# A hybrid decoder trunk on one core: expert weight halves kept in six slots each, the low ones in place of the raw units, and the result row read and stored later

## The chip, the core and the metric

One core of a Trainium2 chip. The metric is device microseconds of one execution. Before the change: 1559.73 us, the median of 3 runs (1559.48 to 1559.91). The profiled execution is another one, of 1559.23 us.

## What is computed

Two pre-norm residual layers over 256 tokens of width 1024. Each adds a mixer (an SSD branch and stick-breaking attention) and a cross attention, and then a feed-forward block: layer 0 a dense SwiGLU, layer 1 the top two of eight SwiGLU experts. Only the experts are touched by the change:

```python
def swiglu(u, w_gate, w_up, w_down):
    return (jax.nn.silu(u @ w_gate) * (u @ w_up)) @ w_down
...
    for e in range(N_EXPERTS):
        out = out + combine[..., e:e + 1] * swiglu(u, w_gate[e], w_up[e], w_down[e])
```

with inner width 2816. A final RMSNorm gives the output. All is fp32.

## The kernel before, in words

**Units.** The weights are cut into units of 128 x 2048 fp32 (1 MiB) that stand in HBM in the order of use. A unit goes through three engines. SyncE (SP) loads it into a slot of `raw`; ScalarE (ACT) writes a rounded copy, the high half `whi`; VectorE (DVE) writes raw minus high, the low half `wlo`. TensorE (PE) then makes each product of three: high by high, high by low, low by high (function `three`, lines 1773 to 1775), and counts `unit_used` when it has read a unit.

**Experts.** Their units begin at number MOE0. Experts are worked through in pairs, two experts of 11 chunks each; a pair is 22 chunks and 66 units, and the data used need four pairs, 264 units. A chunk takes 256 of the 2816 inner columns. Chunk c of a pair has two gate-and-up units (PE line 1773 with operand `xn_r`) and one down unit (operand `hT_hi`). In step c PE works on unit 3c+2 (first half of the gate and up of chunk c+1), turns the activations of chunk c by two transposes (line 2375), works on 3c+3 (the other half) and then on 3c+4, the down unit of chunk c. "Unit 37" below is number 37 within its pair.

**Buffers.** For the experts `raw_e` has 6 slots, `whi` and `wlo` have 3 each (HL). SP loads unit u when `lo_made` says that the low half of unit u-6 is made (line 394). ACT makes the high half of unit u when PE has used unit u-3 (`split_e`, lines 983 to 990); DVE follows it (`split_e`, lines 1671 to 1675).

**Order on ACT and DVE.** It is written out by hand, the same for each chunk c: split 3c+2; the SiLU of chunk c (ACT line 1036, which waits for unit 3c) and its product with up (DVE line 1708); split 3c+3; split 3c+4; the high and low half of the turned activations (`hT_out`, ACT line 1003, DVE line 1680). A boundary between two pairs has the gathers of the next pair's tokens (`gathered`), splits 65 to 68 of the old pair, of which 66 to 68 are units 0 to 2 of the next.

**Results.** Each expert's sum over its 11 chunks stands in two PSUM banks. `y_out` (lines 967 to 975) waits until its last down unit is used, reads the banks into `y_f` on ACT (line 971), waits for that itself, and issues the store to `y_rows` from ACT's queue (line 974). It stands after split 3c+3 of chunk 11 and, at the end of a pair, between splits 67 and 68. PE may start the next sum only after that read (`result_read`): ahead of the down unit of chunk 11, and at a boundary ahead of unit 2 of the new pair.

**Router rows.** In the first pair DVE also works out where each token's rows will stand (`rows_of_tokens`, lines 1634 to 1650: 13 small operations), all at chunk 4, between splits 3c+3 and 3c+4. GpSimd gathers those rows in the last pair.

Of the kernel before, what the change touches and what calls it, by code (L numbers as in the profile page):

```python
# [36 lines left out]
P = 128  # L37
# [13 lines left out]
NE = 8  # L51
# [3 lines left out]
RAW_E = 6  # L55
HL = 3
NSEM = 11
EU = 3 * CH
# [3 lines left out]
PAIR_Y = 3 * CH + 2  # L62
assert EU2 % RAW_E == 0
VISITS = 2 * NE
# [68 lines left out]
def trunk(nc, x, mem, units, w_dt, w_router, gains, convw, rows, gain_rows, out):  # L133
    ctx = ExitStack()
    with ctx:
# [20 lines left out]
        raw = sb("raw", [P, RAW, UNIT])  # L156
        raw_e = sb("raw_e", [P, RAW_E, UNIT], over="raw")
        xpad = sb("xpad", [P, CT * (S + CONV - 1)])
        zs = sb("zs", [P, NT, 512])
# [3 lines left out]
        whi = sb("whi", [P, HL, UNIT], F32R)  # L163
        wlo = sb("wlo", [P, HL, UNIT], F32R)

        u_both = sb("u_both", [P, 2, KD, S], F32R)
# [209 lines left out]
        def raw_at(u):  # L376
            return (raw if u < MOE0 else raw_e)[:, slot_of(u), :]

        block = ctx.enter_context(nc.Block())


        @block.sync
        def _(sp):
# [3 lines left out]
            def load_experts(first, groups, again=0):  # L387

                with sp.Fori(0, groups) as g:
                    for j in range(NSEM):  # L390
                        slot = sp.snap((g * NSEM + (first + j - MOE0 + RAW)) % RAW_E)
                        unit = sp.snap(g * NSEM + (first + j - again))
                        free = sp.snap(g * NSEM + (first + j - RAW_E + 1))
                        sp.wait_ge(lo_made, free)
                        sp.dma_start(raw_e[:, bass.ds(slot, 1), :], units[bass.ds(unit, 1)].rearrange("u p n -> p u n"))\
                            .then_inc(landed[(first + j) % NSEM], 16)

            def load_again(first, count, again):

                for u in range(first, first + count):  # L400
                    sp.wait_ge(lo_made, u - RAW_E + 1)
                    sp.dma_start(raw_at(u), units[u - again]).then_inc(landed[u % NSEM], 16)
# [25 lines left out]
            for u in range(MOE0, MOE0 + NSEM):  # L428
                sp.wait_ge(lo_made, u - RAW_E + 1)
                load(u)  # L430
# [92 lines left out]
        def _(act):  # L523
# [3 lines left out]
            def split(u):  # L527

                act.wait_ge(landed[u % NSEM], 16 * (u // NSEM + 1))
                if u >= HL:  # L530
                    act.wait_ge(unit_used, u - HL + 1)
                act.activation(whi[:, u % HL, :], raw_at(u), ACT.Copy).then_inc(hi_made, 1)  # L532

# [432 lines left out]

            def y_out(used, count, visit):

                act.wait_ge(unit_used, used)
                act.wait_ge(y_stored, count * 16)  # L970
                act.activation(y_f[:, :], ps[:, 4:6, :].rearrange("p a b -> p (a b)"), ACT.Copy,  # L971
                               scale=wslot[:, 0:1]).then_inc(e_y, 1)
                act.wait_ge(e_y, count + 1)
                act.dma_start(y_rows[bass.ds(visit, 1)].rearrange("v p d -> p v d"),
                              y_f[:, :].unsqueeze(1)).then_inc(y_stored, 16)

            def pair(m, first, last=False):
# [5 lines left out]
                def split_e(j):  # L983
                    act.wait_ge(landed[(MOE0 + j) % NSEM], at(16 * EU2 // NSEM, 16 * ((MOE0 + j) // NSEM + 1)))
                    act.wait_ge(unit_used, at(EU2, MOE0 + j - HL + 1))


                    act.sem_inc(unit_begun, 1)
                    act.activation(whi[:, (MOE0 + j) % HL, :], raw_e[:, (RAW + j) % RAW_E, :],  # L989
                                   ACT.Copy).then_inc(hi_made, 1)  # L990
# [32 lines left out]
                for c in range(1 if first else 0, CH2):  # L1023
                    if c:
                        split_e(3 * c + 2)
                    if c == (2 if first else 1):
                        slots_out(at(2, 1))
# [9 lines left out]
                    if 3 * c + 3 < EU2:  # L1037
                        split_e(3 * c + 3)
                    if c == CH:
                        y_out(at(EU2, MOE0 + PAIR_Y), at(2, 1), at(2, 0))  # L1040
                    if c and 3 * c + 4 < EU2:
                        split_e(3 * c + 4)
                    if c < CH2 - 1:
                        hT_out(c)
# [11 lines left out]
                split_e(EU2 + 1)  # L1056
                y_out(at(EU2, MOE0 + EU2), at(2, 2), at(2, 1))
                split_e(EU2 + 2)

            pair(0, True)  # L1060
# [22 lines left out]
        def _(dve):  # L1083
# [3 lines left out]
            def split(u):  # L1087

                dve.wait_ge(hi_made, u + 1)
                dve.tensor_tensor(out=wlo[:, u % HL, :], in0=raw_at(u),  # L1090
                                  in1=whi[:, u % HL, :].bitcast(F32), op=ALU.subtract).then_inc(lo_made, 1)

# [540 lines left out]

            def rows_of_tokens():

                again, place, mine, here = (y_row[:, i] for i in range(4))
                low = visits[:, 3:4]
                last = slice(NE - 1, NE)
                link(dve.tensor_scalar(low, visits[:, 1:2], float(2 * P // NE), -0.5, ALU.mult, ALU.add))
                link(dve.tensor_scalar(again, rank2[:, :, 0:NE], P - 0.5, float((NE - 1) * P), ALU.is_gt, ALU.mult))  # L1640
                link(dve.tensor_tensor(out=place, in0=again, in1=rank2[:, :, 0:NE], op=ALU.add))
                link(dve.scalar_tensor_tensor(place, frst, -float(P), place, ALU.mult, ALU.add))
                link(dve.tensor_scalar(place, place, float(NE * P), None, ALU.add))
                link(dve.tensor_scalar(here[:, :, last], rank2[:, :, last], low, float(2 * NO_ROW), ALU.is_gt, ALU.mult))
                link(dve.tensor_tensor(out=place[:, :, last], in0=place[:, :, last], in1=here[:, :, last], op=ALU.add))
                link(dve.tensor_scalar(place, place, float(NO_ROW), None, ALU.min))
                for n, one in enumerate((one0, one1)):
                    link(dve.tensor_tensor(out=mine, in0=one, in1=place, op=ALU.mult))
                    link(dve.tensor_reduce(y_row_f[:, n, :], mine, AX.X, ALU.add))
                dve.tensor_copy(y_row_i[:, :], y_row_f[:, :, :].rearrange("p n t -> p (n t)")).then_inc(r_done, 1)  # L1650

# [13 lines left out]
            def pair(m, first, last=False):  # L1665
# [5 lines left out]
                def split_e(j):  # L1671
                    dve.wait_ge(hi_made, at(EU2, MOE0 + j + 1))
                    dve.tensor_tensor(out=wlo[:, (MOE0 + j) % HL, :], in0=raw_e[:, (RAW + j) % RAW_E, :],  # L1673
                                      in1=whi[:, (MOE0 + j) % HL, :].bitcast(F32),
                                      op=ALU.subtract).then_inc(lo_made, 1)
# [26 lines left out]
                for c in range(1 if first else 0, CH2):  # L1702
# [7 lines left out]
                    if 3 * c + 3 < EU2:  # L1710
                        split_e(3 * c + 3)
                    if first and c == 4:
                        rows_of_tokens()
                    if last and CH + 6 <= c < CH + 10:
# [55 lines left out]
        def _(pe):  # L1770
# [16 lines left out]
            def w(buf, u, k, c, n, width):  # L1787

                return buf[:, u % HL, k * width + c:k * width + c + n]

# [553 lines left out]
            def pair(m, first, last=False):  # L2344
# [43 lines left out]
                def steps(i, c, expert, before_up=None, before_down=None, turn=None, start=False, stop=False, down=True):  # L2388

                    gate_up_e(i * 2 + (c + 1), i * 6 + (MOE0 + 3 * c + 2), 2, (c + 1) % 2, 0, expert, not turn)  # L2390
                    turn() if turn else turn_e(i * 2 + c, c)
                    if before_up:
                        before_up()
                    gate_up_e(i * 2 + (c + 1), i * 6 + (MOE0 + 3 * c + 3), 0, (c + 1) % 2, 1, expert, False)
                    if before_down:
                        before_down()
                    if down:
                        down_e(i * 2 + c, i * 6 + (MOE0 + 3 * c + 4), 1, c, start, stop)

# [15 lines left out]
                def result_read(v):  # L2415

                    pe.wait_ge(e_y, at(2, v + 1))

                def gather_next():

# [9 lines left out]
                else:  # L2430
# [3 lines left out]
                    gate_up_e(0, MOE0 + 1, 1, 0, 1, 0, False)  # L2434
                    result_read(0)
                    steps(0, 0, 0, before_down=lambda: slots_of(0), turn=lambda: turn_e(0, 0), start=True)
                steps(0, 1, 0, before_down=(lambda: slots_of(0)) if first else None)
# [11 lines left out]
                if not last:  # L2449
                    pe.wait_ge(ue_lo_out, at(4, 6))  # L2450
                    gather(1, NEXT_BANKS)
                    down_e(CH2 - 1, MOE0 + EU2 - 1, 2, 1, False, True)

# [25 lines left out]

            last(-2, 1, 0).then_inc(unit_used, 1)  # L2480
            pe.wait_ge(e_act, n_more * CH2 + 2 * CH2)
# [6 lines left out]
            keep(0)  # L2488
            last(-1, 2, 1)
            keep(1)  # L2490
# [94 lines left out]
```

## Time and profile before

| | |
|---|---|
| median of 3 runs | 1559.73 us |
| profiled execution, own time | 1559.23 us |
| its span, first to last instruction | 1557.5 us |
| around the span | 1.7 us |
| PE busy | 1526.4 us, 98% |
| DVE busy | 1206.6 us, 77% |
| ACT busy | 993.8 us, 64% |
| raw_e loads | 264 of 1 MiB, median 6.6 us to landing |

The matmul rows overlap: one is shown as 0.39 us though the next starts 0.23 us later, so busy time on PE is no measure of idle time below some tenths. Engines are named as in the profile: PE is TensorE, DVE is VectorE, ACT is ScalarE, SP is SyncE, POOL is GpSimd; ACTq and SPq are their DMA-issuing parts.

### The profile page before, as it was taken

The page shows a single profiled execution, that of the slowest core. Times are in us where ns is not written, and L with a number is a line of the kernel's source. Part 1 is how long each engine was busy: PE and PEld are TensorE (multiplying, and loading weights), DVE is VectorE, ACT ScalarE, POOL GpSimd, SP SyncE. Part 2 cuts the span into 40 slices and gives each one's busy share as a digit, 9 for nine tenths or more (in the row PEclk, how much of TensorE's full clock was granted, in tenths as well). Part 3 has the DMA queues.
Part 4 walks back from the last instruction along what each step waited for, and adds up shares of the span by engine and source line. Part 5 has one row for each costly group of instructions (what it writes and reads, how often), then busy time and mean ns, then how long its engine had stood idle before and what let it go on. Part 6 is the DMA issues. An engine that isn't in the chain of part 4 may idle for free.

```text
span 1557.5 us, 22112 instructions
## 1 busy us (share of the span) xinstructions
PE 1526.4 (98%) x8006; PEld 1291.1 (83%) x8006; DVE 1206.6 (77%) x1136; ACT 993.8 (64%) x1031; POOL 84.1 (5%) x81
## 2 busy tenths in 40 slices
PE   7999999999999999999999999999999999999998
PEld 7988889888888988889778888787887878878786
DVE  5696766666565796766799898888978889788897
ACT  5664545555555664546677776777767777677775
POOL 3011100000000110100000000000000000000020
PEclk9999999999999999999999999999999999999999
DMA  7344445954554244546489999999989999999993
GB/s 276 136 158 166 169 157 184 394 217 175 205 186 167 109 163 162 187 153 233 157 324 358 364 377 339 355 380 358 379 339 358 374 360 375 340 355 376 357 411 147
DMA packets 61016, 419.67 MB, mean 269 GB/s; under 512 B 7040, under 2 KB 7168, under 8 KB 12432
## 3 DMA queue, kind: packets, MB, share of 16 engines
q1 hardware_dynamic: 56016, 399.77, 68.1%
q10 hardware_dynamic: 3200, 12.58, 2.0%
q0 software_dynamic: 1728, 6.36, 1.1%
q8 instruction: 45, 0.74, 0.2%
q14 instruction: 27, 0.22, 0.0%
HBM read 405.06 MB, written 13.63 MB: 269 GB/s over the span
## 4 chain that ended last, share of the span: by engine, by line
PE 89%; DVE 6%; ACT 3%; issue 2%; POOL 0%; ACTq 0%; DVEq 0%; POOLq 0%
PE ps L1773 25%; PE ps L1775 25%; PE ps L1774 25%; PE ps L1780 5%; PE ps L1784 2%; ACT whi L989 2%; DVE wlo L1090 1%; DVE wlo L1673 1%; PE ps L2375 1%; PE ps L2072 1%; PE ps L1854 1%; DVE xc L1268 1%; ACT y_f L971 1%; PE ps L1871 0%; PE ps L1976 0%
## 5 line engine op out<-in xcount | busy, mean ns | idle before, releaser
L1673 DVE TENSOR_TENSOR wlo<-raw_e,whi 128x2048 fp32r<-128x2048 f32 x261 | 597.8, 2291 | 92.3 <-ACT whi L989 85.0
L989 ACT ACTIVATE whi<-raw_e 128x2048 fp32r<-128x2048 f32 x261 | 499.3, 1914 | 64.8 <-PE ps L1775 47.6
L1090 DVE TENSOR_TENSOR wlo<-raw,whi 128x2048 fp32r<-128x2048 f32 x112 | 257.3, 2303 | 90.4 <-ACT whi L532 90.4
L1773 PE MATMUL ps<-whi,xn_r 128*128 128x512 f32 x696 | 279.2, 401 | 4.0 <-DVE wlo L1673 4.0
L1775 PE MATMUL ps<-wlo,xn_r 128*128 128x512 f32 x696 | 272.2, 391 | 0.0
L1774 PE MATMUL ps<-whi,o_both 128*128 128x512 f32 x696 | 271.4, 390 | 0.0
L532 ACT ACTIVATE whi<-raw 128x2048 fp32r<-128x2048 f32 x112 | 214.4, 1915 | 61.0 <-PE ps L1775 59.9
L1773 PE MATMUL ps<-whi,hT_hi 128*128 128x512 f32 x440 | 173.6, 394 | 6.9 <-DVE hT_lo L1680 5.2
L1775 PE MATMUL ps<-wlo,hT_hi 128*128 128x512 f32 x440 | 171.5, 390 | 0.0
L1774 PE MATMUL ps<-whi,hT_lo 128*128 128x512 f32 x440 | 171.4, 390 | 0.0
L1773 PEld LDWEIGHTS ps<-whi,xn_r 128*128 128x128 f32 x696 | 130.7, 188 | 30.4 <-DVE wlo L1673 6.0
L1775 PEld LDWEIGHTS ps<-wlo,xn_r 128*128 128x128 f32 x696 | 130.6, 188 | 28.1
L1774 PEld LDWEIGHTS ps<-whi,o_both 128*128 128x128 f32 x696 | 131.0, 188 | 24.6
L1773 PE MATMUL ps<-whi,u_both 128*128 128x512 f32 x296 | 117.4, 397 | 1.3 <-DVE u_both L1137 0.7
L1775 PE MATMUL ps<-wlo,u_both 128*128 128x512 f32 x296 | 115.4, 390 | 0.0
L1774 PE MATMUL ps<-whi,u_both 128*128 128x512 f32 x296 | 115.3, 389 | 0.0
L1780 PE MATMUL ps<-u_both,whi 128*128 128x512 f32 x320 | 111.6, 398 | 0.0
L1773 PEld LDWEIGHTS ps<-whi,hT_hi 128*128 128x128 f32 x440 | 82.6, 188 | 26.5 <-DVE wlo L1673 8.0
L1775 PEld LDWEIGHTS ps<-wlo,hT_hi 128*128 128x128 f32 x440 | 82.6, 188 | 17.7
L1774 PEld LDWEIGHTS ps<-whi,hT_lo 128*128 128x128 f32 x440 | 82.7, 188 | 16.8 <-issue 0.2
L1773 PE MATMUL ps<-u_both,whi 128*128 128x256 f32 x336 | 96.0, 286 | 0.0
L1774 PE MATMUL ps<-u_both,wlo 128*128 128x256 f32 x336 | 95.1, 283 | 0.0
(360 smaller groups left out, 2295.5 us busy)
## 6 DMA issues: line engine op xcount, KB each, us to landing
raw_e<-units SPq DMA_DIRECT2D x264, 1024.0 KB, 6.6
raw<-units SPq DMA_DIRECT2D x115, 1024.0 KB, 4.8
y_rows<-y_f ACTq DMA_DIRECT2D x1, 8704.0 KB, 35.1
y_rows<-y_f ACTq DMA_DIRECT2D x7, 512.0 KB, 4.6
xtok<-mem POOLq DMA_DIRECT2D x2, 1024.0 KB, 7.2
xc<-gain_rows POOLq DMA_DIRECT2D x4, 512.0 KB, 6.6
h<-x SPq DMA_DIRECT2D x2, 512.0 KB, 4.0
out<-xn SPq DMA_DIRECT2D x1, 512.0 KB, 2.6
```

The source lines that it names most:

```text
L532: act.activation(whi[:, u % HL, :], raw_at(u), ACT.Copy).then_inc(hi_made, 1)
L971: act.activation(y_f[:, :], ps[:, 4:6, :].rearrange("p a b -> p (a b)"), ACT.Copy, scale=wslot[:, 0:1]).then_inc(e_y, 1)
L989: act.activation(whi[:, (MOE0 + j) % HL, :], raw_e[:, (RAW + j) % RAW_E, :], ACT.Copy).then_inc(hi_made, 1)
L1090: dve.tensor_tensor(out=wlo[:, u % HL, :], in0=raw_at(u), in1=whi[:, u % HL, :].bitcast(F32), op=ALU.subtract).then_inc(lo_made, 1)
L1268: ins = dve.scalar_tensor_tensor(xc[:, f, :], src, cw[:, w0 + i:w0 + i + 1], xc[:, f, :], ALU.mult, ALU.add)
L1673: dve.tensor_tensor(out=wlo[:, (MOE0 + j) % HL, :], in0=raw_e[:, (RAW + j) % RAW_E, :], in1=whi[:, (MOE0 + j) % HL, :].bitcast(F32), op=AL ...
L1773: pe.matmul(o, a_hi, b_hi, start=start, stop=False)
L1774: pe.matmul(o, a_lo, b_hi, start=False, stop=False)
L1775: return pe.matmul(o, a_hi, b_lo, start=False, stop=stop)
L1780: return pe.matmul(o.rearrange("p (a s) -> p a s", a=2), w_hi, both[:, :, k, :], start=(k == 0), stop=stop)
L1784: ins = pe.matmul(o[:, 0:S], w_lo, hi[:, k, :], start=False, stop=False)
L1854: ins = pe.transpose(ps[:, 2 + r, S * k + P * t:S * k + P * t + P], xn[:, t, P * f:P * f + P], ident[:, :])
```

## The change

For the experts the low half of a unit is written over the unit itself, in its slot of `raw_e`; the space of `whi` and `wlo` together becomes six slots of high halves, `whi_e`. SP now waits for `unit_used` of unit u-6 in place of `lo_made`, and ACT for unit u-6 in place of u-3 (HL_E). `y_out` is split into `y_copy`, after split 3c+4 of chunk 11 and after split 68, and `y_store`, after split 3c+2 of chunk 12 and behind the copy at a boundary. PE's `result_read(0)` moves from ahead of unit 2 to ahead of unit 4, the pair's first down unit. `rows_of_tokens` is spread over chunks 3 to 12. PE's operands take the new slots; no instruction that computes is added or removed.

```diff
+HL_E = 2 * HL
...
+        wlo_e = sb("wlo_e", [P, RAW_E, UNIT], F32R, over="raw")
...
+        whi_e = sb("whi_e", [P, HL_E, UNIT], F32R, over="whi")
+        assert at["wlo"] == at["whi"] + 4 * HL * UNIT
...
+        def hi_e(j):
+            return whi_e[:, (MOE0 + j) % HL + HL * (j // HL % 2), :]
+
+        def lo_e(j):
+            return wlo_e[:, (RAW + j) % RAW_E, :]
...
-                        sp.wait_ge(lo_made, free)
+                        sp.wait_ge(unit_used, free)
...
             for u in range(MOE0, MOE0 + NSEM):
-                sp.wait_ge(lo_made, u - RAW_E + 1)
+                sp.wait_ge(lo_made if u < MOE0 + RAW_E else unit_used, u - RAW_E + 1)
...
-            def y_out(used, count, visit):
+            def y_copy(used, count):
 
                 act.wait_ge(unit_used, used)
                 act.wait_ge(y_stored, count * 16)
                 act.activation(y_f[:, :], ps[:, 4:6, :].rearrange("p a b -> p (a b)"), ACT.Copy,
                                scale=wslot[:, 0:1]).then_inc(e_y, 1)
+
+            def y_store(count, visit):
+
                 act.wait_ge(e_y, count + 1)
...
                 def split_e(j):
                     act.wait_ge(landed[(MOE0 + j) % NSEM], at(16 * EU2 // NSEM, 16 * ((MOE0 + j) // NSEM + 1)))
-                    act.wait_ge(unit_used, at(EU2, MOE0 + j - HL + 1))
+                    act.wait_ge(unit_used, at(EU2, MOE0 + j - HL_E + 1))
...
                         split_e(3 * c + 2)
+                    if c == CH + 1:
+                        y_store(at(2, 1), at(2, 0))
...
                         split_e(3 * c + 3)
-                    if c == CH:
-                        y_out(at(EU2, MOE0 + PAIR_Y), at(2, 1), at(2, 0))
                     if c and 3 * c + 4 < EU2:
                         split_e(3 * c + 4)
+                    if c == CH:
+                        y_copy(at(EU2, MOE0 + PAIR_Y), at(2, 1))
...
                 split_e(EU2 + 1)
-                y_out(at(EU2, MOE0 + EU2), at(2, 2), at(2, 1))
                 split_e(EU2 + 2)
+                y_copy(at(EU2, MOE0 + EU2), at(2, 2))
+                y_store(at(2, 2), at(2, 1))
...
-                    dve.tensor_tensor(out=wlo[:, (MOE0 + j) % HL, :], in0=raw_e[:, (RAW + j) % RAW_E, :],
-                                      in1=whi[:, (MOE0 + j) % HL, :].bitcast(F32),
+                    dve.tensor_tensor(out=lo_e(j), in0=raw_e[:, (RAW + j) % RAW_E, :],
+                                      in1=hi_e(j).bitcast(F32),
...
-                    if first and c == 4:
-                        rows_of_tokens()
+                    if first:
+                        rows_of_tokens(c)
...
-                    result_read(0)
-                    steps(0, 0, 0, before_down=lambda: slots_of(0), turn=lambda: turn_e(0, 0), start=True)
+                    steps(0, 0, 0, before_down=first_slots, turn=lambda: turn_e(0, 0), start=True)
```

`first_slots()` is `result_read(0)` and then `slots_of(0)`. `rows_of_tokens(c)` issues two of the operations at c = 3, 10 and 11 and one at each other chunk from 4 to 12; each still waits for the one before it.

## Rows read from the trace of the kernel before

**Rows 1.** The page: its first line, and the chain that ended last by engine.

```profile
span 1557.5 us, 22112 instructions
...
PE 89%; DVE 6%; ACT 3%; issue 2%; POOL 0%; ACTq 0%; DVEq 0%; POOLq 0%
```

**Rows 2.** PE's waits from 805 to 1545 us: total, times, longest.

```profile
PE ps L1773 <- DVE wlo L1673: 5.7, 9, 0.8
PE ps L1773 <- DVE hT_lo L1680: 5.2, 5, 1.4
PE ps L2375 <- DVE sbw L1708: 0.8, 3, 0.3
```

**Rows 3.** Timeline around chunk 11 of pair 0: start, duration, engine, line, operation.

```profile
863.16 0.39 PE L1773 MATMUL ps<-whi,xn_r 128*128 128x512 f32 x1
...
869.34 1.91 ACT L989 ACTIVATE whi<-raw_e 128x2048 fp32r<-128x2048 f32 x1
...
871.78 1.12 ACT L971 ACTIVATE y_f<-ps,wslot 128x1024 f32<-128x1024 f32 x1 [0.53 <-PE ps L1775]
...
873.44 1.92 ACT L989 ACTIVATE whi<-raw_e 128x2048 fp32r<-128x2048 f32 x1 [0.54 <-ACT y_f L971]
...
874.31 0.38 PE L2375 MATMUL ps<-ident,sbw 128*128 128x128 f32 x2
...
877.05 0.39 PE L1775 MATMUL ps<-wlo,xn_r 128*128 128x512 f32 x1
...
877.60 0.42 DVE L1680 TENSOR_TENSOR hT_lo<-ps,hT_hi 128x256 fp32r<-128x256 f32 x1
...
878.16 0.47 PE L1773 MATMUL ps<-whi,hT_hi 128*128 128x512 f32 x1 [0.72 <-DVE hT_lo L1680]
```

**Rows 4.** Timeline around chunk 4 of pair 0, DVE and PE.

```profile
812.88 0.15 DVE L1639 TENSOR_SCALAR visits<-visits 128x1 f32<-128x1 f32 x1
...
815.39 0.17 DVE L1650 CAST y_row_i<-y_row_f 128x4 uint32<-128x4 f32 x1
...
818.24 0.47 PE L1773 MATMUL ps<-whi,hT_hi 128*128 128x512 f32 x1 [1.41 <-DVE hT_lo L1680]
```

**Rows 5.** Timeline at the boundary of pairs 0 and 1; last row: pairs 1 and 2.

```profile
966.43 1.92 ACT L989 ACTIVATE whi<-raw_e 128x2048 fp32r<-128x2048 f32 x1 [0.53 <-ACT y_f L971]
...
970.22 0.38 ACT L1036 ACTIVATE sbw<-ps 128x256 f32<-128x256 f32 x1 [1.88 <-PE ps L1775]
970.50 1.91 ACT L989 ACTIVATE whi<-raw_e 128x2048 fp32r<-128x2048 f32 x1
...
970.72 0.50 PE L1773 MATMUL ps<-whi,xn_r 128*128 128x512 f32 x1 [0.54 <-DVE wlo L1673]
...
974.79 0.50 PE L1773 MATMUL ps<-whi,xn_r 128*128 128x512 f32 x1 [0.84 <-DVE wlo L1673]
...
978.55 0.50 PE L1773 MATMUL ps<-whi,hT_hi 128*128 128x512 f32 x1 [0.37 <-DVE wlo L1673]
...
1172.98 0.50 PE L1773 MATMUL ps<-whi,hT_hi 128*128 128x512 f32 x1 [0.67 <-DVE wlo L1673]
```

**Rows 6.** The loop's loads, line 395: issue to landing.

```profile
DMA to landing us min/median/max: 4.7/6.6/10.6
```

**Rows 7.** DMA issues from 1490 to 1500 us: count, size, median us to landing.

```profile
raw_e<-units SPq DMA_DIRECT2D x4, 1024.0 KB, 9.9
```

**Rows 8.** The 128x512 operations on DVE: L1447 in place, L1655 not.

```profile
L1447 DVE TENSOR_TENSOR h<-h,ps x8: 677/681/689, 218.8 to 700.1; 128x512 f32<-128x512 f32 x8
...
L1655 DVE TENSOR_TENSOR o_both<-ps,xn_r x16: 680/683/692, 774.6 to 1351.3; 128x512 fp32r<-128x512 f32 x16
```

**Rows 9.** DMA from 805 to 1545 us: packets, bytes, mean rate.

```profile
DMA packets 37107, 264.50 MB, mean 357 GB/s; under 512 B 4128, under 2 KB 4128, under 8 KB 5536
```

**Rows 10.** Windows: busy time by engine, granted clock, DMA share, GB/s.

```profile
1320.00:1340.00 20.00, 20.00 (x92) 16.48 (x91) 17.88 (x13) 14.86 (x12) 0.00 (x0) 1.00 1.00 386
...
1500.00:1520.00 20.00, 20.00 (x92) 16.18 (x91) 19.14 (x14) 14.61 (x13) 0.00 (x0) 1.00 1.02 425
```

More of the change, by code:

```diff
@@ L62 @@
 PAIR_Y = 3 * CH + 2
-assert EU2 % RAW_E == 0
+assert EU2 % RAW_E == 0 and EU2 % HL_E == 0
 VISITS = 2 * NE
@@ L400, in load_again @@
                 for u in range(first, first + count):
-                    sp.wait_ge(lo_made, u - RAW_E + 1)
+                    sp.wait_ge(unit_used, u - RAW_E + 1)
                     sp.dma_start(raw_at(u), units[u - again]).then_inc(landed[u % NSEM], 16)
@@ L428, in _ @@
             for u in range(MOE0, MOE0 + NSEM):
-                sp.wait_ge(lo_made, u - RAW_E + 1)
+                sp.wait_ge(lo_made if u < MOE0 + RAW_E else unit_used, u - RAW_E + 1)
                 load(u)
@@ L531, in split @@
                     act.wait_ge(unit_used, u - HL + 1)
-                act.activation(whi[:, u % HL, :], raw_at(u), ACT.Copy).then_inc(hi_made, 1)
+                act.activation(whi[:, u % HL, :] if u < MOE0 else hi_e(u - MOE0), raw_at(u), ACT.Copy).then_inc(hi_made, 1)
             def feed(upto):
@@ L984, in split_e @@
                     act.wait_ge(landed[(MOE0 + j) % NSEM], at(16 * EU2 // NSEM, 16 * ((MOE0 + j) // NSEM + 1)))
-                    act.wait_ge(unit_used, at(EU2, MOE0 + j - HL + 1))
+                    act.wait_ge(unit_used, at(EU2, MOE0 + j - HL_E + 1))
                     act.sem_inc(unit_begun, 1)
-                    act.activation(whi[:, (MOE0 + j) % HL, :], raw_e[:, (RAW + j) % RAW_E, :],
+                    act.activation(hi_e(j), raw_e[:, (RAW + j) % RAW_E, :],
                                    ACT.Copy).then_inc(hi_made, 1)
@@ L1089, in split @@
                 dve.wait_ge(hi_made, u + 1)
-                dve.tensor_tensor(out=wlo[:, u % HL, :], in0=raw_at(u),
-                                  in1=whi[:, u % HL, :].bitcast(F32), op=ALU.subtract).then_inc(lo_made, 1)
+                dve.tensor_tensor(out=wlo[:, u % HL, :] if u < MOE0 else lo_e(u - MOE0), in0=raw_at(u),
+                                  in1=(whi[:, u % HL, :] if u < MOE0 else hi_e(u - MOE0)).bitcast(F32), op=ALU.subtract).then_inc(lo_made, 1)
             def feed(upto):
@@ L1632, in weights, with rows_of_tokens @@
                                       op=ALU.add).then_inc(r_twice, 1)
-            def rows_of_tokens():
+            def rows_of_tokens(c):
                 again, place, mine, here = (y_row[:, i] for i in range(4))
@@ L1638, in rows_of_tokens @@
                 last = slice(NE - 1, NE)
[L1639 to L1647, printed above, removed]
+                if c == 3:
+                    link(dve.tensor_scalar(low, visits[:, 1:2], float(2 * P // NE), -0.5, ALU.mult, ALU.add))
+                    link(dve.tensor_scalar(again, rank2[:, :, 0:NE], P - 0.5, float((NE - 1) * P), ALU.is_gt, ALU.mult))
+                elif c == 4:
+                    link(dve.tensor_tensor(out=place, in0=again, in1=rank2[:, :, 0:NE], op=ALU.add))
+                elif c == 5:
+                    link(dve.scalar_tensor_tensor(place, frst, -float(P), place, ALU.mult, ALU.add))
+                elif c == 6:
+                    link(dve.tensor_scalar(place, place, float(NE * P), None, ALU.add))
+                elif c == 7:
+                    link(dve.tensor_scalar(here[:, :, last], rank2[:, :, last], low, float(2 * NO_ROW), ALU.is_gt, ALU.mult))
+                elif c == 8:
+                    link(dve.tensor_tensor(out=place[:, :, last], in0=place[:, :, last], in1=here[:, :, last], op=ALU.add))
+                elif c == 9:
+                    link(dve.tensor_scalar(place, place, float(NO_ROW), None, ALU.min))
+                elif c in (10, 11):
+                    one, n = ((one0, 0), (one1, 1))[c - 10]
@@ L1648, in rows_of_tokens @@
                     link(dve.tensor_tensor(out=mine, in0=one, in1=place, op=ALU.mult))
                     link(dve.tensor_reduce(y_row_f[:, n, :], mine, AX.X, ALU.add))
-                dve.tensor_copy(y_row_i[:, :], y_row_f[:, :, :].rearrange("p n t -> p (n t)")).then_inc(r_done, 1)
+                elif c == 12:
+                    dve.tensor_copy(y_row_i[:, :], y_row_f[:, :, :].rearrange("p n t -> p (n t)")).then_inc(r_done, 1)
             def gathered(count, b, bank):
@@ L1787, in w @@
             def w(buf, u, k, c, n, width):
-                return buf[:, u % HL, k * width + c:k * width + c + n]
+                cols = slice(k * width + c, k * width + c + n)
+                if u < MOE0:
+                    return buf[:, u % HL, cols]
+                return (hi_e(u - MOE0) if buf is whi else lo_e(u - MOE0))[:, cols]
             def begin(l, name, j, part=0):
@@ L2388, in steps @@
                 def steps(i, c, expert, before_up=None, before_down=None, turn=None, start=False, stop=False, down=True):
-                    gate_up_e(i * 2 + (c + 1), i * 6 + (MOE0 + 3 * c + 2), 2, (c + 1) % 2, 0, expert, not turn)
+                    gate_up_e(i * 2 + (c + 1), i * 6 + (MOE0 + 3 * c + 2), 3 * c + 2, (c + 1) % 2, 0, expert, not turn)
                     turn() if turn else turn_e(i * 2 + c, c)
@@ L2393, in steps @@
                         before_up()
-                    gate_up_e(i * 2 + (c + 1), i * 6 + (MOE0 + 3 * c + 3), 0, (c + 1) % 2, 1, expert, False)
+                    gate_up_e(i * 2 + (c + 1), i * 6 + (MOE0 + 3 * c + 3), 3 * c + 3, (c + 1) % 2, 1, expert, False)
                     if before_down:
@@ L2397, in steps @@
                     if down:
-                        down_e(i * 2 + c, i * 6 + (MOE0 + 3 * c + 4), 1, c, start, stop)
+                        down_e(i * 2 + c, i * 6 + (MOE0 + 3 * c + 4), 3 * c + 4, c, start, stop)
                 def slots_of(v):
@@ L2417, in result_read, with first_slots @@
                     pe.wait_ge(e_y, at(2, v + 1))
+                def first_slots():
+                    result_read(0)
+                    slots_of(0)
                 def gather_next():
@@ L2451, in pair @@
                     gather(1, NEXT_BANKS)
-                    down_e(CH2 - 1, MOE0 + EU2 - 1, 2, 1, False, True)
+                    down_e(CH2 - 1, MOE0 + EU2 - 1, EU2 - 1, 1, False, True)
             pair(0, True)
@@ L2478, in keep @@
                               start=True, stop=False)
-            last(-2, 1, 0).then_inc(unit_used, 1)
+            last(-2, EU2 - 2, 0).then_inc(unit_used, 1)
             pe.wait_ge(e_act, n_more * CH2 + 2 * CH2)
@@ L2488, in _ @@
             keep(0)
-            last(-1, 2, 1)
+            last(-1, EU2 - 1, 1)
             keep(1)
```

## The prediction

> **What bounds the kernel now.** I read the page's chain first: 89% of the span is PE, 6% DVE, 3% ACT [rows 1]. So the span is PE's stream of matmuls plus the places where PE stops, and only those places can be won, since the change takes no matmul away. Next I read PE's own waits over the experts' stretch: 17 stops with 5.7 + 5.2 + 0.8 = 11.7 us [rows 2]. The bracket of a stop understates it. In rows 3 the last matmul before a stop begins at 877.05 and the next at 878.16, 1.11 us apart, where matmuls that follow each other are 0.23 apart, so 0.88 us is lost and the bracket says 0.72. I add 0.16 to each bracket: 11.7 + 17 x 0.16 = 14.4 us is all that PE loses to other engines in this stretch, 0.9% of the span. That is the ceiling. A difference under 0.2% (3.1 us) is about what a measurement of this kernel can't tell from no change.
>
> The timeline says where the 17 are. **Mid-pair**, four: `y_out` on ACT waits for the last down unit of an expert, and split 37 stands behind it. **Rows of tokens**, one, the longest. **Boundaries**, twelve: four in each of three.
>
> **Part 1, the copy behind split 37.** Before, ACT ends split 36 at 869.34 + 1.91 = 871.25, waits for PE, copies at 871.78, issues the store and starts split 37 at 873.44; the low half and then hT_lo of chunk 11 follow, hT_lo at 877.60, and PE, free at 877.05 + 0.23 = 877.28, starts the down unit at 878.16 [rows 3]. Afterwards split 37 starts at 871.25 if its unit has landed, since its high half has a slot of its own. It ends at 873.2; DVE, busy with 36 until about 873.6, makes the low half of 37 until 875.9 and hT_lo until 876.3, 1.0 us ahead of 877.28. The copy (1.12) runs from 873.2 to 874.3, ahead of the turned activations, which come after 874.31 + 0.4, and ahead of 877.28, when PE needs the banks. The store is issued behind split 38, at about 877, where ACT has only to wait for unit 36, which PE ends at about the same time: its 0.34 us and its wait for the copy, long over, cost nothing, and the SiLU behind it has about a microsecond of cover. All four stops go. With the next part they are the five of the hT_lo row: 5.2 + 5 x 0.16 = 6.0 us.
>
> **Part 2, rows of tokens spread.** In one lump 13 chained operations hold DVE from 812.88 to 815.56, 2.7 us, and PE's stop is 1.41 + 0.16 = 1.6 us [rows 4]. Spread, a chunk gets 0.2 us, at three of them 0.4. hT_lo is ready some 0.8 to 1.0 us early in an undisturbed chunk (worked out for chunk 11 above: 0.6 left there with 0.4 more). They are covered; were that slack gone, all 2.7 us would be paid. Counted in the 6.0.
>
> **Part 3, boundaries.** Here I follow each stop, as an earlier finish may only wait longer later. The first (0.54 in the bracket, at 970.72) is the low half of split 68, which stood behind the copy: split 68 starts at 966.43 and would start at about 964.5. The second (0.84, at 974.79) is split 69. But split 69 begins at 970.50 because the SiLU ahead of it in ACT's order waits until PE has used unit 67, at 970.2 [rows 5]. That moment doesn't move with split 68: PE ends unit 67 unstopped either way. So PE gets through unit 68 0.7 us sooner and waits 0.7 us longer for 69, which starts at 974.79 as before: gain nil. What is gained is behind it: the transposes come 0.9 us sooner, ACT starts splits 70 and 71 0.8 us sooner, and the third stop goes: 0.37 + 0.16 here and 0.67 + 0.16 at the next two boundaries (one of these is shown), 2.2 us in all [rows 5]. The `result_read` move costs nothing: the copy now ends at about 967.5, and PE asks for it at 978. The small stops before the last transposes of a pair (0.8 us, [rows 2]) wait for a SiLU whose order is unchanged; they stay.
>
> **Part 4, the same six slots held longer.** SP's wait is now for PE's reading of unit u-6 in place of its low half. What queues behind SP's wait is only later loads. In steady work 37's load is issued when PE has read unit 31, at 863.16 plus 0.4 for the event and the issue, and ACT can first use it at 871.25 [rows 3]: 7.7 us, and DVE's order and the 1.0 us above let it be 1.4 late, so up to 9.1 us from issue to landing costs nothing. Worked out the same way, with 12 x 0.228 = 2.7 us a unit, the loads of 36 and 38 may take 9.4. The loads took 4.7 to 10.6, median 6.6 [rows 6], so the common load is covered; but in the last pair, when POOL gathers rows, four in a row have a median of 9.9 [rows 7]. Of the some eight such loads two or three are down units, at 0.8 beyond cover, and one stop shifts the rest: I take 1.0 us lost, between 0 (the loads space themselves out) and 3.
>
> **Part 5, places.** The low half is now written over its own input. No row has this for 2048 columns; the nearest are 128x512 operations, one in place at 0.681, one not at 0.683 [rows 8], so nil. An end of 0.2 us either way per split would hide in DVE's slack except at boundaries, under 1 us. Instructions that compute are as many as before, the register work too.
>
> **Sum.** -6.0 - 2.2 + 1.0 = -7.2 us. Against the profiled execution: span 1557.5 to 1550.3, own time 1559.2 to 1552.0; the median of the runs stands 0.5 above that execution, so 1552.5.
>
> **A rule that speaks against it.** Over the whole stretch the core moves 264.50 MB at a mean of 357 GB/s [rows 9], yet single windows of 20 us, with PE never short of units, moved 386 and 425 [rows 10]. The Trainium skill ("DMA: Bandwidth & Descriptors", section "Specifications") puts the limit of HBM for one core at about 358 GB/s. By that rule 264.50 MB take 739 us, the whole 740 us stretch, and nothing could be won. The trace does not agree with it: the two windows pass the figure by 8 and 19%. What the rule would do here is the first rival below, worked out from rows.
>
> **The rivals.**
> *The loads are the bound already.* The DMA share is 1.00 and 1.02 in the two windows [rows 10], and if 357 GB/s over the stretch were what the loads can sustain, a PE that stops less would only wait for landings: 264.50 MB at 357 take 741 us as now, and the time stays 1559.7 (within 1559 to 1561). For it: the share, and landings that stay near 7 us. Against it: the two windows [rows 10]. 0.12.
>
> *Slots held longer starve ACT: slower.* One mechanism: the down unit's load, issued only at PE's reading of unit u-6. If landings rise from a median of 6.6 to the 9.9 of the last pair throughout, each down unit is 0.8 late; one delay passes on to the load six units on, so it is paid once in two chunks, 44 times: 35 us against 8.2 won, 1586. It decides from 9.3 us: (9.3 - 9.1) x 44 = 8.8. For it: 9.9 and 10.6 do occur. Against it: the rate of issue is as before, one in 2.8 us, and a landing time grows with what is queued. 0.08.
>
> *The boundaries are cured too.* If the first two stops of each boundary also go, the 5.7 row goes whole: 9 x 0.16 + 5.7 = 7.1 in place of 2.2, 1547.6. Against it: ACT's order. 0.05. I keep it with the faster cases.
>
> **How the numbers follow.** The forecast, 7.2 won, has 0.75; with it faster by over 0.2% has 0.80, within 0.2% 0.12, slower 0.08. The forecast's own bounds are 1550.5 (no loss to loads, restarts cheaper after a stop) and 1555 (3 us to loads, a stop mid-pair half kept). The range reaches to 1547.5 on the cured side and to 1558.5 on the side of the loads, and leaves out the starved case and most of the no-change one.
>
> **What would show it.** PE's waits in the stretch: the hT_lo row from 5.2 us in 5 to under 1; the wlo row from 9 stops to 6, the second of each boundary longer, 1.5 in place of 0.84. The `y_f` copy 1.9 us later than before in its chunk and no store ahead of split 37. SPq waits on PE, not on DVE. Split (ACT line 989) waiting for landings anywhere but in the last pair, or landings above 9 us in the first, would make the second rival right; PE's stops gone with the span unmoved would make the first right, as matmuls would then be further apart than 0.23 us.

## The result and the profile after

The change made the kernel slower: 1565.97 us, median of 6 runs (1565.70 to 1566.53), against 1559.61 before on the same chip; the ratio is 1.0042 (95% interval 1.0029 to 1.0055). The prediction was 1552.5, between 1547.5 and 1558.5: 13.5 us off, and the wrong side.

I read the kernel after in the same order as before. First the page's line of the span and its chain, which answers to [rows 1]: still PE, and more of it, 92% in place of 89%.

```profile
span 1564.4 us, 22126 instructions
...
PE 92%; DVE 4%; ACT 2%; issue 1%; DMA 1%; POOL 0%; DVEq 0%; ACTq 0%; SPq 0%; POOLq 0%
```

Then PE's waits in the experts' stretch, which answer to [rows 2]:

```profile
PE ps L1798 <- DVE wlo_e L1698: 4.7, 3, 1.6
PE ps L2403 <- DVE sbw L1733: 0.7, 3, 0.3
PE ps L1798 <- DVE hT_lo L1705: 0.7, 1, 0.7
```

Of 17 stops with 11.7 us, 7 with 6.1 us are left. The four mid-pair stops and the one at chunk 4 are gone, the boundary has one stop of 1.6 us where it had three, and the one new stop of 0.7 us lies in the last pair at 1519.96 us. With the 0.16 us that the prediction adds to each bracket, PE stops some 7 us less (5.6 + 10 x 0.16), and yet the kernel takes 6.4 us more. The time must be inside the running matmuls. Ten matmuls in a row from the middle of pair 0, first of the kernel before, then of the one after; what counts is the start in the first column:

```profile
910.64 0.39 PE L1774 MATMUL ps<-whi,o_both 128*128 128x512 f32 x1
...
912.68 0.39 PE L1774 MATMUL ps<-whi,hT_lo 128*128 128x512 f32 x1
```

```profile
910.65 0.39 PE L1798 MATMUL ps<-whi_e,xn_r 128*128 128x512 f32 x1
910.88 0.40 PE L1799 MATMUL ps<-whi_e,o_both 128*128 128x512 f32 x1
911.12 0.40 PE L1800 MATMUL ps<-wlo_e,xn_r 128*128 128x512 f32 x1
911.36 0.39 PE L1798 MATMUL ps<-whi_e,xn_r 128*128 128x512 f32 x1
...
912.75 0.39 PE L1798 MATMUL ps<-whi_e,hT_hi 128*128 128x512 f32 x1
```

Nine steps take 2.04 us before, 227 ns each, and 2.10 us after, 233 ns each. It is so in every chunk: over the experts' stretch the mean distance between the starts of neighbouring 128x512 matmuls (those between 200 and 260 ns), called the step below, is 227.9 ns before and 232.9 after. 264 units of 12 such matmuls make 3168; times 5.0 ns that is 15.8 us, enough for the whole miss. The granted clock is 1.00 in both. Each matmul row is shown as busy for 0.39 or 0.40 us, longer than either step, so a step that grows by 6 ns leaves no idle time between the rows, and no view of waits has it.

### The profile page after: what moved, and what is told of

It is laid out like the page before. It is cut to its first block, busy times and chain, and to the rows that moved or that the text cites. A ratio compares the mean times of both kernels' runs of the same rounds, so it can differ in the third digit from the quotient of the medians.

```text
span 1564.4 us, 22126 instructions
## 1 busy us (share of the span) xinstructions
PE 1539.4 (98%) x8006; PEld 1292.9 (83%) x8006; DVE 1201.7 (77%) x1136; ACT 984.0 (63%) x1031; POOL 83.8 (5%) x81
## 4 chain that ended last, share of the span: by engine, by line
PE 92%; DVE 4%; ACT 2%; issue 1%; DMA 1%; POOL 0%; DVEq 0%; ACTq 0%; SPq 0%; POOLq 0%
PE ps L1798 26%; PE ps L1799 26%; PE ps L1800 26%; PE ps L1805 5%; PE ps L1809 2%; PE ps L2403 1%; DVE wlo L1106 1%; PE ps L1882 1%; PE ps L2100 1%; ACT whi_e L1002 1%; DVE xc L1284 1%; DMA raw_e<-units 1%; DVE wlo_e L1698 1%; PE ps L1899 0%; PE ps L2004 0%
## 5 line engine op out<-in xcount | busy, mean ns | idle before, releaser
L1698 DVE TENSOR_TENSOR wlo_e<-raw_e,whi_e 128x2048 fp32r<-128x2048 f32 x261 | 591.8, 2290 | 98.6 <-ACT whi_e L1002 97.0
L1002 ACT ACTIVATE whi_e<-raw_e 128x2048 fp32r<-128x2048 f32 x261 | 489.5, 1908 | 3.1 <-DMA raw_e<-units 2.3
L1798 PE MATMUL ps<-whi_e,xn_r 128*128 128x512 f32 x696 | 280.6, 403 | 4.7 <-DVE wlo_e L1698 4.7
L1799 PE MATMUL ps<-whi_e,o_both 128*128 128x512 f32 x696 | 275.9, 396 | 0.0
L1800 PE MATMUL ps<-wlo_e,xn_r 128*128 128x512 f32 x696 | 274.7, 395 | 0.0
L1800 PEld LDWEIGHTS ps<-wlo_e,xn_r 128*128 128x128 f32 x696 | 130.9, 188 | 29.7
L1799 PEld LDWEIGHTS ps<-whi_e,o_both 128*128 128x128 f32 x696 | 131.0, 188 | 27.8
L1798 PE MATMUL ps<-whi_e,hT_hi 128*128 128x512 f32 x352 | 139.7, 397 | 0.7 <-DVE hT_lo L1705 0.7
L1799 PE MATMUL ps<-whi_e,hT_lo 128*128 128x512 f32 x352 | 139.6, 397 | 0.0
L1800 PE MATMUL ps<-wlo_e,hT_hi 128*128 128x512 f32 x352 | 138.8, 394 | 0.0
```

The lines of the kernel that those rows point to most:

```text
L1002: act.activation(hi_e(j), raw_e[:, (RAW + j) % RAW_E, :], ACT.Copy).then_inc(hi_made, 1)
L1698: dve.tensor_tensor(out=lo_e(j), in0=raw_e[:, (RAW + j) % RAW_E, :], in1=hi_e(j).bitcast(F32), op=ALU.subtract).then_inc(lo_made, 1)
L1798: pe.matmul(o, a_hi, b_hi, start=start, stop=False)
L1799: pe.matmul(o, a_lo, b_hi, start=False, stop=False)
L1800: return pe.matmul(o, a_hi, b_lo, start=False, stop=stop)
```

## The experiments

**Theories.** *A, shared slots*: a matmul that reads a slot into which loads land and which DVE writes in place is slower. *B, address*: what counts is where in some small block of bytes the low half begins, against the high half and the stationary tiles. Counted from the start of the kernel's SBUF space, `raw` begins at 0, `whi`, `wlo` (57472, 82048) and the stationary `xn_r`, `o_both` (155776, 139392) and, for the down units, `hT_hi`, `hT_lo` (174208, 178304) all leave 128 when divided by 256; the low halves, which are moving tiles as the high ones are, went from remainder 128 to 0. *C, six high slots* slow the matmuls.

**Order of the change, buffers of before.**

```diff
-                        sp.wait_ge(unit_used, free)
+                        sp.wait_ge(lo_made, free)
...
-            return whi_e[:, (MOE0 + j) % HL + HL * (j // HL % 2), :]
+            return whi[:, (MOE0 + j) % HL, :]
...
-            return wlo_e[:, (RAW + j) % RAW_E, :]
+            return wlo[:, (MOE0 + j) % HL, :]
...
-                    act.wait_ge(unit_used, at(EU2, MOE0 + j - HL_E + 1))
+                    act.wait_ge(unit_used, at(EU2, MOE0 + j - HL + 1))
```

> The kernel after with the buffers of before: three high and three low slots of their own, and both waits of before; the orders of the change (copy and store split and later, rows spread, the later read of the result on PE) stay. If the matmuls became slower through the places and not the order (all three theories below), a matmul step in the experts is 0.227 us as before and not 0.233, the stops mid-pair and at chunk 4 are gone, and the time is 6 to 9 us under before: 1551 to 1554. If the order slows the matmuls, it stays near 1566.

Measured 1550.58 us, 0.9944 (0.9927 to 0.9961) of before, step 228.0 ns. PE's waits:

```profile
PE ps L1798 <- DVE wlo L1698: 5.0, 3, 1.7
PE ps L2403 <- DVE sbw L1733: 0.8, 3, 0.3
```

The reordering alone wins 8.8 us, within the 6 to 9 named (the time itself is 0.4 us under the range), and none of it needs the new slots.

**Only the low halves in raw.** As the kernel after, with three high slots and ACT's old wait:

```diff
-            return whi_e[:, (MOE0 + j) % HL + HL * (j // HL % 2), :]
+            return whi[:, (MOE0 + j) % HL, :]
...
-                    act.wait_ge(unit_used, at(EU2, MOE0 + j - HL_E + 1))
+                    act.wait_ge(unit_used, at(EU2, MOE0 + j - HL + 1))
```

> The kernel after, but with three high slots at the addresses of before and ACT's wait of before; only the low halves are in raw's slots. Theory A (shared slots: a matmul that reads slots into which loads land and DVE writes in place is slower): step 0.233, time 1564 to 1568. Theory B (address: what counts is where the low half lies against the high one and the stationary tiles, by some alignment): also 0.233. Theory C (six high slots over both areas slow the matmuls): step 0.227 and 1550 to 1554.

1565.56 us (1.0039, 1.0025 to 1.0053), step 232.8 ns. Theory C falls.

**The experts' raw slots 128 bytes further on.** As the kernel after; four loads at the change from layer 1 to the experts wait one unit longer, since the slots now overlap their neighbours by 128 bytes:

```diff
-        raw_e = sb("raw_e", [P, RAW_E, UNIT], over="raw")
-        wlo_e = sb("wlo_e", [P, RAW_E, UNIT], F32R, over="raw")
+        raw_e = sb("raw_e", [P, RAW_E, UNIT], over="raw", skip=128)
+        wlo_e = sb("wlo_e", [P, RAW_E, UNIT], F32R, over="raw", skip=128)
```

> The kernel after with the experts' six raw slots, and so the low halves, 128 bytes further on; then the low halves begin at the same remainder modulo 8192 bytes (128) as the high halves and the stationary tiles, as they did before the change, where they now begin at 0. Theory B: step 0.227, time 1549 to 1553. Theories A and C: step 0.233, 1564 to 1568.

1552.25 us (0.9955, 0.9938 to 0.9972), step 228.0 ns, nine steps again in 2.04 us:

```profile
909.74 0.39 PE L1798 MATMUL ps<-whi_e,hT_hi 128*128 128x512 f32 x1
...
911.78 0.39 PE L1798 MATMUL ps<-whi_e,hT_hi 128*128 128x512 f32 x1
```

128 bytes are worth 13.7 us. Theory A falls too: the low halves still stand where loads land, and are still written in place. The Trainium skill ("SBUF — State Buffer", section "SBUF: two separate sides") says that engine ports and DMA ports of SBUF are apart and don't contend; this run agrees, with 228.0 ns beside loads at 373 GB/s (from 900 to 940 us).

**The kernel before, its low slots moved off.**

```diff
+        gap = sb("gap", [P, 32])
         wlo = sb("wlo", [P, HL, UNIT], F32R)
```

> The kernel before with the low slots, and all that stands behind them, 128 bytes further on, so that high and low halves no longer have the same remainder; nothing else. Theory B: the steps grow from 0.227 to about 0.233 us in the experts and perhaps in the layers, 15 to 30 us slower: 1575 to 1590. Theories A and C: no difference, 1559 to 1561.

1563.23 us (1.0025, 1.0015 to 1.0035), step 229.2 ns in the experts. Slower, as B says and neither other theory allows, but by 3.8 us and not 15 to 30: here the stationary tiles moved along, and I had not priced that.

**Matmuls by themselves.** The rest of the computation is left out. Blocks of 36 matmuls, the tiles' start offsets as below (`wh`, `wl` of the two stationary tiles, `mh`, `ml` of the two moving ones); SBUF is filled once, no load and no other engine runs beside them. It is one execution, with the granted clock at 1.00:

```python
mm(b, WH + wh + 1024 * k, MH + mh + 2048 * k, first, False)
mm(b, WL + wl + 1024 * k, MH + mh + 2048 * k, False, False)
mm(b, WH + wh + 1024 * k, ML + ml + 2048 * k, False, last)
```

> Matmuls by themselves, the rest of the computation left out: blocks of 36 in the order high by high, low by high, high by low (stationary tiles Wh, Wl, moving tiles Mh, Ml), each block with other start offsets in bytes. If the step depends on where moving tiles begin against each other, the block with all at 128 has 227 ns, the block with Ml at 0 has 233, and Ml at +128 with the stationary ones too has 229; blocks with all four at the same offset are equal if only the difference counts, and differ if the offset itself does. If none of the blocks differ by over 1 ns, the pace depends on something else of the whole kernel, as the other engines' reads of the same tiles.

Merged timeline rows from inside four blocks: (duration - 0.39) / (count - 1) is the step.

```profile
68.66 6.53 PE L57 MATMUL ps<-v 128*128 128x512 f32 x28
...
101.69 7.16 PE L57 MATMUL ps<-v 128*128 128x512 f32 x30
...
118.67 6.57 PE L57 MATMUL ps<-v 128*128 128x512 f32 x28
...
346.24 6.57 PE L57 MATMUL ps<-v 128*128 128x512 f32 x28
```

| start offsets Mh, Ml, Wh = Wl | as in | step alone, ns | step in the kernel, ns |
|---|---|---|---|
| 128, 128, 128 | before | 227.4 | 227.9 |
| 128, 0, 128 | after | 233.4 | 232.9 |
| 128, 64, 128 | run below | 228.9 | 229.3 |
| 128, 256, 256 | before, low slots moved | 228.9 | 229.2 |

Of the other 36 blocks: with all four tiles at the same offset (0, 32, 64, 192, 256, 384) 226.7 to 227.4; with the low moving tile off by -96, -32, -16, 16, 32, 64, 96, 128 or 384 it is 231 to 236, off by 256 or 1024 it is 226.7; with the stationary tiles off by 128 it is 232.4, by 256 226.7. So the offset itself doesn't count, the difference does, and at multiples of 256 bytes it costs nothing. How much it costs elsewhere isn't given by the remainder alone: the low moving tile 128 further on has 231.2, 128 back or 384 further on 233.3; 64 further on it has 232, 64 back 228.9.

**A middle dose.** As the run with 128 bytes, with `skip=64`.

> The kernel after with the experts' raw slots 64 bytes further on in place of 128: low halves begin 64 bytes off the high halves by the remainder modulo 256. In the blocks of matmuls by themselves a low half 64 bytes off had 228.9 ns a step against 233.3 at 128 off and 227 at none. If the offset alone sets the pace, the step in the experts is 229 to 230 ns, and with 3132 such steps the time lies 3 to 6 us over the run with 128 bytes and 9 to 12 us under the kernel after: 1554.5 to 1558. If only the exact alignment of before helps, 233 ns and 1564 to 1568.

1555.91 us (0.9978, 0.9968 to 0.9987), step 229.3: inside the forecast, 3.7 us over the run with 128 bytes.

**Other shapes, by themselves.**

> Matmuls by themselves again, the rest of the computation left out: the same triples as fp32r with 512 and with 256 moving columns, and as bf16 with both, each with eight sets of start offsets. If the cost of unlike offsets is one of fetching 4-byte elements, fp32r shows it at both widths (6 ns at 128 off) and bf16 shows none; if it is one of starting a tile, all four show about the same nanoseconds for each matmul.

```profile
132.76 2.44 PE L60 MATMUL ps<-v 128*128 128x256 f32 x19
...
153.74 3.00 PE L60 MATMUL ps<-v 128*128 128x256 f32 x25
```

Neither branch held. At fp32r with 512 columns it is as above (226.7, and 228.9 to 233.3 for unlike offsets). At 256 columns the sign turns: like offsets 120 ns (first row, (2.44 - 0.28) / 18), the stationary tiles 64 bytes off 113 (second row), the other unlike sets 117 to 119. bf16 with 512 columns shows a median of 215 to 216 for all eight sets, with 256 columns 109 to 110.

**Rows of tokens alone**, on the kernel before:

```diff
-                    if first and c == 4:
-                        rows_of_tokens()
+                    if first:
+                        rows_of_tokens(c)
```

> The kernel before with the rows of tokens spread over chunks 3 to 12 and nothing else. By the terms of the prediction the one stop of 1.6 us goes and the four mid-pair stops stay: 1.2 to 2 us under before, 1557.5 to 1558.3. If the spread operations stop PE elsewhere, no difference.

1557.86 us (0.9990, 0.9980 to 1.0000): 1.5 us, one stop fewer.

**The last stop of a boundary.** On the run with the order alone, ACT and DVE both take split 3 ahead of chunk 0's SiLU and product:

```diff
+                    if c == 0:
+                        split_e(3)
                     act.wait_ge(unit_used, at(EU2, MOE0 + up_unit(c) + 1))
...
+                    if c == 0:
+                        split_e(3)
                     dve.wait_ge(e_silu, at(CH2, c + 1))
```

> The first experiment (order of the change, buffers of before), and in pairs after the first the split of unit 3 ahead of the SiLU and the product of chunk 0 on ACT and DVE. If the remaining stop of each boundary (1.5 us in the bracket) comes from that SiLU standing ahead of the split, all three go: 4 to 5 us under that experiment, 1545.5 to 1547. If another wait takes its place (the transposes of chunk 0 waiting for the product, now behind the low half), half of it or less: 1548 to 1550.

1556.86 us (0.9980, 0.9971 to 0.9990): 6.3 us worse than without, outside both branches. The stop moved, to the transposes (1.0 us, behind the product) and to unit 4 (1.5), and then the granted clock fell. Windows, their last columns clock, DMA share, GB/s, and PE rows behind the second stop:

```profile
970.00:975.00 5.00, 3.78 (x20) 1.00 1.03 431
975.00:980.00 5.00, 3.68 (x11) 0.74 0.65 210
```

```profile
976.32 0.50 PE L1802 MATMUL ps<-whi,hT_hi 128*128 128x512 f32 x1 [1.51 <-DVE wlo L1700]
...
978.16 0.63 PE L1802 MATMUL ps<-whi,hT_hi 128*128 128x512 f32 x1
978.59 0.63 PE L1803 MATMUL ps<-whi,hT_lo 128*128 128x512 f32 x1
```

From 977.7 to 980.7 a step is 0.43 us in place of 0.23, with the granted clock at 0.50, the lower of the two levels: some 8 matmuls, 1.6 us, at each of three boundaries. That is 4.8 of the 6.3 us; PE's stops, 7.4 us in place of 5.8, are most of the rest.

**The same on ACT alone**, DVE keeping the product first:

> As the experiment with split 3 first, but only on ACT; on DVE the product of chunk 0 stays ahead of the low half of unit 3. If the stops there came from DVE's order, PE waits once per boundary, about 0.5 us less than with the change's order, and the granted clock stays 1.00 there: 1548.5 to 1550.5. If a stop there costs clock again, 1552 to 1557.

1549.58 us, 0.9936 (0.9920 to 0.9953) of before: the fastest version run, 9.8 us under the kernel before and 16.4 under the change. The clock stays at 1.00 there. The time is inside the forecast, its working is not quite: PE waits for a low half twice at each boundary and not once, in all 3.7 us in place of 5.0.

## Why the prediction was wrong, by its steps

**Bound by PE's stops.** Right as far as stops go, and it was the root of the miss: "only those places can be won, since the change takes no matmul away" treats the distance between matmuls as fixed. It moved by 5.0 ns.

**Parts 1 and 2**, 6.0 us for five stops. Right: all five are gone, and the rows of tokens alone gave 1.5 us of the 1.6 named.

**Part 3**, 2.2 us. Right, against the simpler reading that all boundary stops go: the first and third went and the second grew, from 0.84 to 1.58 in the bracket, where I had written 1.5. Parts 1 to 3 together, 8.2 us, measured 8.8 (1559.4 to 1550.6).

**Part 4**, 1.0 us lost to held slots. Its size fits: the run with six aligned slots takes 1.7 us more than the one with three, and has two stops more (bracket 0.25 at 1499.5 and 0.75 at 1506.5), both in the last pair where the rows are gathered. Landings in the loop fell to a median of 4.8 us.

**Part 5, places, failed.** It priced DVE writing in place, and that was nil (2290 ns against 2291). It did not price PE reading from the new place. The low halves begin 128 bytes off by the remainder modulo 256, and each matmul of the triple pays, not only the third that reads them. Put back in line, 13.7 us return, and the kernel lands at 1552.25, 0.25 us from the forecast. That it is so near is in part luck: the order won 0.6 us more than parts 1 to 3 say, and held slots cost 0.7 more than part 4 says. The product of step and count, 15.4 us for 4.9 ns between these two runs, is a little more than 13.7; PE's stops, 6.1 us in the slower stream and 6.8 in the faster, make up a part of the difference, and the rest isn't accounted for.

**The rivals.** None had the cause. "The loads are the bound" named matmuls further apart than 0.23 us with the stops gone as its sign, and just that appeared; it was a poor sign, since by the program's waits a load can hold PE up only through ACT's wait for its landing, and that row holds 2.3 us in all. The run with 128 bytes has the same loads and the short step, and the one with the order alone moves the same bytes in 8.8 us less, against the limit in the rule as well. "Slots held longer" gave the right direction with the wrong mechanism: 35 us at landings of 9.9 throughout; they were 4.8.

The only slower kernel that I had priced was the starved one; every unknown cost had its bounds taken from rows of waits. A per-matmul cost times 3168 had no row and so no bound, and the range ended under the time of before.

**Open:** what in the chip makes the difference between starts count, why it is free at multiples of 256 bytes, and why it costs less in one direction than in the other. The blocks show that it needs neither loads nor another engine; that it lies between the fetch of a stationary tile and of a moving one is argued, not shown.

## What to carry to other kernels

When a buffer moves, compare the distance between the starts of neighbouring matmuls before and after, in ns, before any wait is read; 6 ns on 3168 matmuls outweighed every stop of this kernel. For fp32r matmuls with 512 columns, keep stationary and moving tiles at the same start modulo 256 bytes, and work the addresses out from the layout, as no name in the code shows them. And separate a reordering from the buffers that it came with: here the order held all of the gain.

## What the hardware showed that I had not expected

- The start of one of four tiles, 128 bytes off, lengthens all three matmuls of the triple: 227, 227, 226 ns become 230, 236, 234.
- At 256 columns like offsets are the slowest case, 120 against 113 to 119 ns; for bf16 the eight sets of offsets lie within 1 ns at either width.
- Two stops of 1.0 and 1.5 us within 6 us were followed by a granted clock of 0.74 over 5 us; at the other two boundaries of that run, with stops of 0.6 and 1.5 and of 0.4 and 1.5, it fell as well. One stop of 1.6 us, as in the kernel after, was followed by none below 1.00, nor were the three at each boundary of the kernel before, of at most 0.84.
